# Order of the sets, a second column buffer, and weight sums formed on GpSimd in a fused pooling and gated-convolution block

## The diff under test

In groups of four the output stage's sets go from `M a M b` to `M M a b`, and waits, buffers and the places of the side work follow that order. The next pass's columns are read into two buffers in every pass (the second one in the last two rows of `mg`). In the second pass VectorE no longer forms and stores the sums of the eight `a` and `b` sets. In the third pass (`FP`) those sets are loaded as four blocks, GpSimd forms the four sums in the weight slot, and SyncE's queue stores them in the record for the passes after it. ScalarE gets a small sigmoid at set 25, and the sets' fourth sums are formed one set later.

```diff
@@ -128,7 +128,7 @@
         q, r = divmod(i - 24, 4)
-        return (("M", 2 * q), ("a", q), ("M", 2 * q + 1), ("b", q))[r]
+        return (("M", 2 * q), ("M", 2 * q + 1), ("a", q), ("b", q))[r]
@@ -146,7 +146,8 @@
-NEXT_AT = {27: 0, 29: 1, 30: 2, 32: 3, 33: 4, 35: 5, 36: 6, 38: 7}
+NEXT_AT = {28: 0, 29: 1, 31: 2, 32: 3, 34: 4, 35: 5, 37: 6, 38: 7}
+AT_NEXT = {k: i for i, k in NEXT_AT.items()}
@@ -250,7 +251,7 @@
         gbc0 = sreg[:, 7168:8192].bitcast(BF16)
-        gbc1 = XT[:, 0:512].bitcast(BF16)
+        gbc1 = mg[:, 5, :]
@@ -342,7 +343,11 @@
         def xf_slot(p, k):
-            return k % 2 if p <= FP else 0
+            return k % 2
+
+        def xf_of(p, k):
+
+            return G[k % 2][:] if p <= FP or k % 2 == 0 else mg[:, 6:8, :].rearrange("p k n -> p (k n)").bitcast(F32)
@@ -395,10 +400,11 @@
         s_out = signal("s_out", [(p, i) for p in passes for i in (3, 1, 2, 4)])
-        sy_out = signal("sy_out", [(p, side, i) for p in passes for side in "ab" for i in (3, 1, 2, 4)])
+        sy_out = signal("sy_out", [(p, side, i) for p in passes for side, i in
+                                    [(s, n) for s in "ab" for n in (3, 1, 2)] + [("a", 4), ("b", 4)]])
...
         made += [("XY"[i], j) for j in range(8) for i in range(2)] 
-        made += [n for j in range(8) for n in [("M", j)] + ([("a", j // 2), ("b", j // 2)] if j % 2 == 0 else [])]
+        made += [("M", j) for j in range(8)]
@@ -440,9 +446,16 @@
+
+        branch_sets = [(FP, i) for i in range(40) if SETS[i][0] in "ab"]
...
         for s in range(4):
-            fill_keys[s] = ["adaw"] + [k for k in fast if slots_of[k] == s]
+            fill_keys[s] = ["adaw"]
+            for k in fast:
+                if slots_of[k] == s:
+                    fill_keys[s] += [k, k + ("B12",)] if k in branch_sets else [k]
+        for i in range(2):
+            fill_keys[4 + i] = ["adaw"] + branch_sets[i::2]
@@ -467,6 +480,7 @@
                  for i in range(2)]
+        ws_out = signal("ws_out", [k + (n,) for k in branch_sets for n in (1, 3, 2, 4)])
...
@@ -522,8 +540,7 @@
             w = weight_of(stream[n])
-            formed = keeps(n) if w[0] == "z" else stream[n][1] == 1
-            return t_out((home[w][0], 4)) if formed and w[0] != "f" else None
+            return t_out((home[w][0], 4)) if w[0] == "z" and keeps(n) else None
@@ -775,7 +792,7 @@
                     e.wait_ge(*s_out((p, n)))
-                elif i in (25, 27):
+                elif i in (26, 27):
@@ -786,7 +803,7 @@
                     e.wait_ge(*h_out((p, 7)))
-                elif i == 25:
+                elif i == 26:
@@ -795,6 +812,8 @@
                 sum_made(p, i, 2)
+                if (p, i) in branch_sets:
+                    e.wait_ge(*ws_out((p, i, 2)))
@@ -814,6 +833,8 @@
                 e.wait_ge(*sr_out((p, i)))
+                if (p, i) in branch_sets:
+                    e.wait_ge(*ws_out((p, i, 4)))
...
@@ -1006,7 +1027,7 @@
                     e.wait_ge(*t_out((("A", k // 2), 4)))
-                e.activation(out=hT[p % 2][:, k, :], in_=XF[xf_slot(p, k)][:], func=AF.Identity, scale=1.0,
+                e.activation(out=hT[p % 2][:, k, :], in_=xf_of(p, k), func=AF.Identity, scale=1.0,
...
@@ -1175,6 +1196,9 @@
                         square_next(p + 1, n)
+                    if i == 25:
+
+                        e.activation(out=nwt[:, 61:62], in_=invc[:, 0:1], func=AF.Sigmoid)
@@ -1184,7 +1208,7 @@
                         square_tile(p - 1, n - 1)
-                    if i == 24:
+                    if i == 26:
...
@@ -1399,16 +1422,13 @@
                 e.tensor_tensor(out=mg[:, j, :], in0=V[q][:, 0:TP], in1=T2[q][:], op=ALU.add).then_inc(mg_out.sem, 1)
-                if p == 1 and j % 2 == 0:
-                    for side in "ab":
-                        form((side, j // 2), ("o", 1, side, j), ("o", 1, side, j + 1))
...
                 b = seq_of(p)
-                xf = XF[xf_slot(p, k)]
+                xf = xf_of(p, k)
...
                 e.wait_ge(*rb_in(p))
-                e.scalar_tensor_tensor(out=xf[:], in0=xf[:], scalar=Asc[:, k, b:b + 1], in1=rb[:, 0:1024],
+                e.scalar_tensor_tensor(out=xf, in0=xf, scalar=Asc[:, k, b:b + 1], in1=rb[:, 0:1024],
@@ -1523,7 +1543,7 @@
                 if p > FP:
-                    e.wait_ge(*p7_done((p - 1, 38)))
+                    e.wait_ge(*p7_done((p - 1, 37)))
@@ -1534,7 +1554,7 @@
                 if p > FP:
-                    e.wait_ge(*p3_done((p - 1, 38)))
+                    e.wait_ge(*p3_done((p - 1, 37)))
@@ -1636,12 +1656,16 @@
                 t = T1[1] if side == "a" else T2m[(2 * q + 1) % 3]
-                e.wait_ge(*(c1_read((p, 26 + 4 * q)) if side == "a" else sig_out((p, 2 * q + 1))))
+                e.wait_ge(*(c1_read((p, 25 + 4 * q)) if side == "a" else sig_out((p, 2 * q + 1))))
...
                 e.wait_ge(*(o_out if j % 2 else o_read)((p, "b", j // 2)))
+                if j == 5 and new_seq(p):
+                    e.wait_ge(*wo_out((seq_of(p), 7)))
+                if j >= 6 and p < LAST:
+                    e.wait_ge(*h_out((p + 1, 7)))
...
@@ -1744,8 +1768,8 @@
                     else:
+                        branches(p, 0)
                         h_sum4(p)
-                        branches(p, 0)
@@ -1781,19 +1805,21 @@
                 for i in range(26, 40):
+                    if i == 28:
+                        y_sum4(p, "b")
+                    if p < LAST and i in NEXT_AT:
+                        scale_next(p + 1, NEXT_AT[i])
...
                     if i == 26:
-                        y_sum4(p, "a")
...
                     if i == 27:
-                        y_sum4(p, "b")
+                        y_sum4(p, "a")
+                    if i == 29:
...
                         var_tile(p - 1, 7)
-                    if i == 28:
+                    if i == 31:
                         norm_tile(p - 1, 7)
-                    if p < LAST and i in NEXT_AT:
-                        scale_next(p + 1, NEXT_AT[i])
@@ -1803,6 +1829,7 @@
             c12(LAST, 38)
+            o_second(LAST, 38)
@@ -1930,6 +1957,18 @@
+
+            def form_branch_sums(p, i):
+
+                w = wset_flat[slots_of[p, i]]
+                b22, b11, b21, t1, t2, t3, t4 = [w[:, m * 512:(m + 1) * 512] for m in range(7)]
+                e.wait_ge(*set_in((p, i)))
+                e.tensor_tensor(out=t1, in0=t4, in1=b11, op=ALU.subtract).then_inc(ws_out.sem, 1)
+                e.tensor_tensor(out=t3, in0=b22, in1=t4, op=ALU.subtract).then_inc(ws_out.sem, 1)
+                e.wait_ge(*ws_out((p, i, 1)))
+                e.tensor_tensor(out=t2, in0=b22, in1=t1, op=ALU.subtract).then_inc(ws_out.sem, 1)
+                e.wait_ge(*ws_out((p, i, 2)))
+                e.tensor_tensor(out=t4, in0=b21, in1=t2, op=ALU.subtract).then_inc(ws_out.sem, 1)
@@ -1975,7 +2014,14 @@
                     root_row(p + 1)
-                root_tile(p - 1, 7)
+                if p == FP:
+                    for q in range(4):
+                        form_branch_sums(p, 26 + 4 * q)
+                        form_branch_sums(p, 27 + 4 * q)
+                        if q == 0:
+                            root_tile(p - 1, 7)
+                else:
+                    root_tile(p - 1, 7)
@@ -2027,8 +2073,6 @@
                     e.wait_ge(*st_sq((p - 1, 7)))
-                if t == 0 and p - 2 >= FP and new_seq(p - 2):
-                    e.wait_ge(*wo_out((seq_of(p - 2), 7)))
@@ -2039,7 +2083,9 @@
                     e.wait_ge(*ya_out((p - 1, 6)))
-                e.dma_start(out=XF[at][:], in_=xt_d[k][:, p * TP:(p + 1) * TP]).then_inc(xf_in[at].sem, 16)
+                if p > FP and k == 1:
+                    e.wait_ge(*half_tail((p - 2, 7, 1)))
+                e.dma_start(out=xf_of(p, k), in_=xt_d[k][:, p * TP:(p + 1) * TP]).then_inc(xf_in[at].sem, 16)
@@ -2104,7 +2150,8 @@
-                e.wait_ge(*t_kept(name))
+                if name[0] not in "ab":
+                    e.wait_ge(*t_kept(name))
@@ -2131,9 +2178,22 @@
                     e.wait_ge(*p3_done(ago(p, i, 4)))
+                if ago(p, i, 4) in branch_sets:
+                    e.wait_ge(*sums_kept(ago(p, i, 4)))
...
                     kept_all(SETS[i])
+                if (p, i) in branch_sets:
+                    e.dma_start(out=wset_flat[s][:, 0:1536], in_=rec_d[i][:, 512:2048]).then_inc(fill[s].sem, 16)
+                    e.dma_start(out=wset_flat[s][:, 3072:3584], in_=rec_d[i][:, 0:512]).then_inc(fill[s].sem, 16)
+                    return
+                if (FP, i) in branch_sets:
+                    e.wait_ge(*sums_kept((FP, i)))
...
+
+            def keep_sums(p, i):
+                e.wait_ge(*ws_out((p, i, 4)))
+                e.dma_start(out=rec_d[i][:, 2048:4096],
+                            in_=wset_flat[slots_of[p, i]][:, 1536:3584]).then_inc(fill[4 + branch_sets.index((p, i)) % 2].sem, 16)
@@ -2158,19 +2218,22 @@
                 for i in range(24, 40):
```

(31 more changed lines are left out.)

## The program it belongs to

```python
shift, scale, gate = split(silu(c) @ ada_w + ada_b)
h = rmsnorm(x, norm_g) * (1 + scale) + shift
a_v, a_g, b_B, b_C, b_v, b_g, m_a, m_b = split_cols(h @ w_in + b_in)   # 1024 -> 8 x 1024
# branch A: trailing means over 2, 4, 8, 16 frames (one per group of 256 channels) minus the frame,
# then a 256 x 256 linear map per group
y_a = multiscale_pool_residual(a_v, pool_w) * pool_scale * silu(a_g)
# branch B: depthwise causal convolution of three taps
y_b = b_B * causal_depthwise_conv(b_C * b_v, conv_w, conv_b) * silu(b_g)
merged = sigmoid(m_a) * (y_a @ w_out_a) + sigmoid(m_b) * (y_b @ w_out_b)
x = x + gate * (merged @ w_o)
out = rmsnorm(x, final_g)
```

## Where the time went without the edit

| what | value |
|---|---|
| time, median of 3 runs | 2432.47 us (2427.69 to 2626.3) |
| the profiled execution: its time, its span | 2419.14 us, 2417.6 us |
| spans of the eight cores | 2385.9 to 2417.6 us |
| granted TensorE clock, mean of each core | 0.987 to 0.995 |
| TensorE matmuls busy | 2279.4 us, 94% |
| VectorE busy | 1740.4 us, 72% |
| ScalarE busy | 1142.3 us, 47% |
| GpSimd busy | 159.8 us, 7% |
| DMA | 464.29 MB, mean 192 GB/s |

### Profiler output for the unedited kernel

The page is one execution under the profiler, slowest core; times in us unless marked ns, Lnnn a source line. Parts: engine busy times, 40 slices in busy tenths (PEclk is TensorE's granted clock), DMA queues, the critical chain, the costliest instruction groups (busy, mean ns, idle before and its releaser), DMA issues.

```text
span 2417.6 us, 34443 instructions; the slowest of 8 cores (2385.9 to 2417.6 us)
## 1 busy us (share of the span) xinstructions
PE 2279.4 (94%) x10541; PEld 1026.3 (42%) x10600; DVE 1740.4 (72%) x2191; ACT 1142.3 (47%) x1499; POOL 159.8 (7%) x218
## 2 busy tenths in 40 slices
PE   5999999998799989999899998999999998999998
PEld 3444444443344434444344443444434443444443
DVE  4666356673468886788667896778857897778966
ACT  4223233331146545555456654565555554555544
POOL 2111111110000000000000000000000000000000
PEclk9999999999899999999999999999999999999999
DMA  8799998998846666465564556556564656545462
GB/s 263 122 184 199 212 199 183 204 217 191 227 159 191 200 207 221 159 211 187 184 214 171 193 193 227 190 185 213 175 216 154 210 183 213 198 153 185 154 227 107
DMA packets 122161, 464.29 MB, mean 192 GB/s; under 512 B 14584, under 2 KB 14712, under 8 KB 121984
## 3 DMA queue, kind: packets, MB, share of 16 engines
q1 hardware_dynamic: 92032, 405.63, 52.6%
q0 software_dynamic: 19152, 37.23, 10.6%
q10 hardware_dynamic: 10800, 19.23, 2.7%
HBM read 421.63 MB, written 77.63 MB: 207 GB/s over the span
## 4 chain that ended last, share of the span: by engine, by line
PE 78%; DMA 7%; DVE 6%; issue 4%; ACT 3%; SPq 1%; DVEq 0%; ACTq 0%; POOL 0%; POOLq 0%
PE ps_z L747 52%; PE ps_z L606 17%; PE ps_z L762 7%; PE ps_z L654 2%; DMA sb_wo<-adag 1%; DMA sb_wreg<-ws 1%; DMA sb_g<-xT 1%; DVE sb_g L1411 1%; DMA rec<-sb_u 1%; DMA sb_xn<-adaw 1%; SPq L2192 1%; DMA rec<-sb_wreg 1%; ACT sb_t L1153 1%; DMA rec<-sb_tb 0%; ACT sb_sreg L1100 0%
## 5 line engine op out<-in xcount | busy, mean ns | idle before, releaser
L747 PE MATMUL ps_z<-sb_hT,sb_wreg 128*128 128x512 f16 x3072 | 761.2, 380 | 27.6 <-ACT sb_sreg L1100 20.8
L747 PE MATMUL ps_z<-sb_sreg,sb_wreg 128*128 128x512 f16 x2304 | 593.5, 380 | 2.5 <-DVE sb_sreg L1520 2.5
L747 PEld LDWEIGHTS ps_z<-sb_hT,sb_wreg 128*128 128x128 f16 x3072 | 299.5, 98 | 398.5 <-issue 44.9
L606 PE MATMUL ps_z<-sb_hT,sb_wreg 128*128 128x512 f16 x1856 | 407.9, 379 | 3.5 <-DMA sb_wreg<-ws 1.7
L747 PEld LDWEIGHTS ps_z<-sb_sreg,sb_wreg 128*128 128x128 f16 x2304 | 225.5, 98 | 276.8 <-issue 7.7
L606 PEld LDWEIGHTS ps_z<-sb_hT,sb_wreg 128*128 128x128 f16 x1856 | 181.4, 98 | 222.1 <-issue 4.5
L1153 ACT ACTIVATE sb_t<-ps_z,sb_cvec 128x1024 f32<-128x1024 f32 x144 | 160.5, 1114 | 147.6 <-PE ps_z L747 147.5
L1931 POOL TENSOR_TENSOR sb_nwt<-sb_nwt,sb_mhalf 128x1 f32<-128x1 f32 x62 | 64.3, 1038 | 1732.2 <-DVE sb_nwt L1429 1621.1
L762 PE MATMUL ps_z<-sb_wo,sb_mg 128*128 128x512 bf16 x720 | 171.0, 379 | 3.8 <-DVE sb_xn L1663 1.1
L1104 ACT ACTIVATE ps_z<-ps_z 128x512 f32<-128x512 f32 x240 | 139.9, 583 | 34.8 <-PE ps_z L747 34.1
L1009 ACT ACTIVATE sb_hT<-sb_g,sb_mod 128x1024 f16<-128x1024 f32 x56 | 64.3, 1148 | 169.9 <-DVE sb_g L1411 169.6
(11 more groups left out here) (219 smaller groups left out, 2829.7 us busy)
## 6 DMA issues: line engine op xcount, KB each, us to landing
sb_wreg<-rec SPq DMA_DIRECT2D x240, 896.0 KB, 5.6
sb_xn<-x SPq DMA_DIRECT2D x59, 512.0 KB, 6.6
sb_wreg<-ws POOLq DMA_DIRECT2D x116, 256.0 KB, 8.9
sb_g<-xT SPq DMA_DIRECT2D x56, 512.0 KB, 5.1
y<-sb_xn SPq DMA_DIRECT2D x56, 512.0 KB, 7.0
sb_xt<-x SPq DMA_DIRECT2D x47, 512.0 KB, 7.1
rec<-sb_wreg ACTq DMA_DIRECT2D x72, 256.0 KB, 8.6
rec<-sb_sreg SPq DMA_DIRECT2D x24, 512.0 KB, 10.0
```

The lines of the kernel that those rows point to most:

```text
L606: ins = e.matmul(ps[:, s * 512:(s + 1) * 512], w[:, k, :], src[:, k, s * 512:(s + 1) * 512], start=(k == 0), stop=(k == 7))
L747: ins = e.matmul(ps, w[:, block, k, :], src[:, k, :], start=(new and k == 0), stop=(k == 3), skip_group_check=True)
```

## On the chip

The kernel now needs 3.1% less time.

The changed kernel takes 2352.67 us (median of 4, 2341.37 to 2369.8) against 2430.08 us before (median of 4, one more than in the table above, 2425.59 to 2626.3): the ratio is 0.9693, 95% interval 0.9604 to 0.9783, some 75 us. In some executions of these kernels the cores of a die show a lower granted clock and take some per cent longer; the ratios leave such slow executions out, and with them the one of 2626.3 us. The profiled execution took 2369.8 us, with a span of 2368.2 us on its slowest core; the other seven cores end at 2319.2 to 2348.2 us.

What follows compares the result with a forecast made beforehand. The prediction took TensorE to bound the kernel, so only its idle time and the clock lost after it could be saved. It summed 2432 - 28 - 43 + 6 = 2367 us, stated as 2370 us, range 2343 to 2408.

Steps and rivals of the forecast that it cites:

- What bounds the kernel: Whole kernel: TensorE, busy 94% of the span; only its idle time and the clock lost after it can be saved.
- it is no engine's arithmetic, but sixteen sets of sums going out through three staging buffers: Second pass, output stage: stores of sums hold VectorE, TensorE waits 25.0 us; with 8 us of clock, 28 of 33 saved.
- the second buffer takes that away, and the new order gives the a sums one set more: Fast passes, output stage: VectorE's 16.5 us wait behind column loads goes; "a" sums get one set more; 65 us at stake.
- I take two thirds, 43 us: Six fast passes, output stage: 43 us saved of the 65 us at stake, clock included.
- VectorE's work stays: Fast passes, output stage: VectorE's load is not reduced, given in support of taking two thirds, 43 us.
- For late sums and a slower VectorE I put 6 us: Third pass: GpSimd forms four sums for each of eight sets and TensorE's products wait for them; 6 us lost.
- The way to the other side: Third pass sums 3 us late per set, fast passes each 12 us longer: 2500 us; slower by over 2%, chance 0.05.

## Review

### Why the prediction was right, and where it was not

The forecast was 2370 us, range 2343 to 2408, from 28 us in the second pass, 43 us in the fast passes and 6 us lost. Measured were 2352.67 us, ratio 0.9693 (0.9604 to 0.9783), some 75 us. The sum came near, but one step of its reasoning missed, and all three terms were off in size, partly against each other: the second pass gave 19.5 us and not 28, and the fast passes, with what GpSimd's sums cost them taken off, gave some 54 us and not 43 - 6 = 37. That the total lies so near is in that part luck.

**What bounds the kernel: right.** TensorE's idle time and the clock after it were all there was to win. In the fourth pass's output stage TensorE was busy 98.45 of 108.55 us and is now busy 96.96 of 97.20; from 500 to 640 us, in the second pass, the granted clock of core 0 went from 0.96 to 1.00.

**Second pass, "it is no engine's arithmetic, but sixteen sets of sums going out through three staging buffers": borne out, the size over.** With only the "a" and "b" sums taken from VectorE in the second pass and formed by GpSimd in the third, TensorE's three waits there for the gate multiplication (20.6 us on core 0 before) vanished. These waits stand on all eight cores of each of the three kernels that form those sums in the second pass, 11.8 to 32.3 us, and on no core of the five kernels that do not. No run took the stores away and left the forming; that it is the stores rests on the trace before, where VectorE stood 20.9 us until a store had left its buffer. In the changed kernel the two plain passes are 19.5 us shorter on the mean of five cores, where I put 28. The 25.0 us that I started from are the slowest core's; the mean of the eight cores was 18.1.

**Fast passes, "the second buffer takes that away, and the new order gives the a sums one set more": the step that failed.** It credited the gain to the buffer and the order and left out the place of the column's work in the engines' programs, though the diff moves it. The work has two halves: VectorE scales a column, then ScalarE writes it out. Before, they stood back to back at the end of a step; the change puts them a step apart, by moving VectorE's half to the head of the step or ScalarE's half to a later step. This is the main cause of the measured outcome: the columns' work of the next pass made most of the holes, and it takes the second buffer together with this place to close them, 10.3 of the 12.7 us per pass. The last pass, which has no next columns, hinted at it without any experiment: 99.0 us before, where its neighbours took 110.5. The output stages of the fourth to seventh pass, mean in us:

| kernel | middle output stage | ratio of times |
|---|---|---|
| before | 110.5 | 1 |
| second buffer alone | 107.3 | 0.9914 (0.9872 to 0.9956) |
| all of the change but the buffer | 110.3 | 0.9905 (0.9862 to 0.9948) |
| all of the change but the place | 105.4 | 0.9788 (0.9698 to 0.9878) |
| buffer and place, old order, old sums | 100.2 | 0.9731 (0.9659 to 0.9803) |
| the whole change | 97.8 | 0.9693 (0.9604 to 0.9783) |

The intervals of the last three rows overlap, so what sets these kernels apart rests on the stages.

Of 12.7 us per pass, 3.2 are the buffer's, 7.1 the place's on top of it, and the new order's 2.4 at the end. With the buffer alone a hole of 2.50 us had no DMA in its chain: VectorE scaled a column as the last thing of a full step, ScalarE idled 4.35 us for it, and the copy that TensorE needed stood behind ScalarE's half in its queue. Over these four passes ScalarE idled 69.5 us for scaled columns before and 55.8 us with the buffer alone (core 1), and not at all once the place was changed too; with the place alone put back it idled 56.8 us (core 5). With the whole change but the buffer VectorE waited 116.9 us for columns instead of 12.4, and the stages were no shorter than before. The parts do not add: the place needs the buffer. Whether both ways of parting the halves are needed was not tried. What within the order gives the 2.4 us (the later "a" sums, the pairing of the sets, the small sigmoid) was not taken apart.

**"I take two thirds, 43 us": too cautious for the middle passes, wrong for the third.** They gave 4 x 12.7 = 51 us and the last pass 1.8, practically all that was idle or lost to the clock there; "VectorE's work stays" was no reason for holes to stay, as VectorE is busy 75.84 us in a stage without holes and was busy 76.83 us in one with them. The third pass gave 1.7, as GpSimd's sums took back what it won.

**"For late sums and a slower VectorE I put 6 us": right mechanism, mis-sized.** With the subtractions cut to 8 of 512 columns the third pass's output stage fell from 110.7 to 99.6 us, so they cost 11 us, which rests on one execution. With the second buffer and the place but VectorE's sums kept in the second pass, that stage took 100.6 us. Against VectorE's sums in the second pass GpSimd's are still a gain: 19.5 us won there.

**The way to the other side** (adjacent branch sets cost each fast pass 12 us) did not show: the new order was worth 2.4 us per pass.

### What to carry to other kernels

When an engine off the critical path prepares the next stage between copies that TensorE waits for, look at the place of that work in each engine's queue and not only at the buffer behind it: a second buffer gave 3 us per pass, and putting a step between the two engines' halves of the preparation, so that the second never stands waiting ahead of a copy, 7 more. Without the buffer that place gave nothing. A stage of the same kernel that lacks the work in question (here the last pass, 99.0 against 110.5 us) hints at the size of the stake before anything is tried. Work that is moved to GpSimd pays where it lands: 19.5 us won in one pass cost 11 us in another.

### What the runs showed of the hardware

GpSimd and VectorE slow each other. The same GpSimd subtraction of 128x512 f16 took 1.15 us with VectorE idle (core 0, 879 us) and up to 2.13 us beside VectorE; on core 5 VectorE's 128x2048 f16 sums took 1.99 us beside it and 1.23 us elsewhere, while its 128x512 operation with an operand in PSUM kept its 0.68 us. From that core's trace, 870 to 887 us:

```profile
872.22 2.13 POOL L1969 TENSOR_TENSOR sb_wreg<-sb_wreg 128x512 f16<-128x512 f16 x1
...
873.25 0.68 DVE L1637 TENSOR_TENSOR sb_sreg<-ps_z,sb_sreg 128x512 f32<-128x512 f32 x1
...
883.06 1.99 DVE L1538 TENSOR_TENSOR sb_yb<-sb_yb 128x2048 f16<-128x2048 f16 x1
...
883.93 2.13 POOL L1967 TENSOR_TENSOR sb_wreg<-sb_wreg 128x512 f16<-128x512 f16 x1
```

The Trainium skill, "SBUF — State Buffer", section "SBUF: two separate sides", says that a VectorE operation with two SBUF inputs and a GpSimd operation that reads SBUF take a shared port pair in turns, each for its whole length; the three durations agree with it in kind.

The granted clock can be low without an idle TensorE before it. In the changed kernel's profiled execution, 120 to 240 us, TensorE was busy all of the time on both of these cores, core 5 first and core 1 second:

```profile
120.00:240.00 120.00, 120.00 (x474) 50.93 (x473) 68.40 (x96) 32.97 (x36) 15.54 (x29) 0.81 0.87 149
```

```profile
120.00:240.00 120.00, 120.00 (x573) 55.48 (x572) 78.01 (x114) 40.88 (x45) 23.06 (x41) 1.00 1.05 196
```

That is 99 matmuls fewer in the same time. From their first matmul, core 5 took 680.1 us for the plain passes and core 1 took 632.3, and core 5's span of 2368.2 us sets the time of this execution. So stages were compared on cores whose clock stayed up. The low clock came to two neighbours at once: core 4 had 0.81 from 80 to 240 us just as core 5 had. In the other traces too it stands on cores 0 and 1, 2 and 3, 4 and 5 or 6 and 7 together, and never on one of them alone. What starts it no run shows. The Trainium skill, "TensorE: Matmul & The Clock Gate", section "Seeing it yourself", tells of a limiter at 13/16 of the clock, which is 0.81; it has the whole die fall, and here cores 6 and 7 of the same die kept 0.998 and 0.995 over the span.
